# A hybrid GLA / differential-attention step on one core: order of the vector and scalar queues at the two FFN entries and in the output projection

**Profiler page.** One profiled execution on the slowest core, in us unless ns is written; L12 is line 12 of the kernel. 1 busy time (PEld: TensorE's weight loads), 2 busy tenths in 40 slices (PEclk: granted clock), 3 DMA queues, 4 the chain that ended last, 5 costly groups with the idle time before them and its releaser, 6 DMA issues.

```text
span 1672.3 us, 28352 instructions
## 1 busy us (share of the span) xinstructions
PE 1621.5 (97%) x10988; PEld 1521.8 (91%) x10988; DVE 1173.8 (70%) x2033; ACT 845.3 (51%) x1460; POOL 97.4 (6%) x147
## 2 busy tenths in 40 slices
PE   6999999998999999999999999998989999999997
PEld 4878788798999999999989999998889999999997
DVE  5546465688857758767767787787898588586775
ACT  4634525366424525334547777786664254252443
POOL 1211110200000000000000000000000000000000
PEclk9999999999999999999999999999989999999998
DMA  9544453532433423332322222213122232232312
GB/s 320 165 158 139 126 191 113 190 94 74 122 108 102 120 75 87 121 92 92 99 69 79 64 76 64 69 55 120 56 76 70 83 96 72 74 89 64 102 40 87
DMA packets 230393, 171.06 MB, mean 102 GB/s; under 512 B 10643, under 2 KB 210998, under 8 KB 230262
## 3 DMA queue, kind: packets, MB, share of 16 engines
q1 hardware_dynamic: 216182, 120.37, 25.0%
q0 software_dynamic: 14080, 48.90, 8.6%
HBM read 160.32 MB, written 4.72 MB: 99 GB/s over the span
## 4 chain that ended last, share of the span: by engine, by line
PE 92%; DVE 4%; ACT 1%; issue 1%; DMA 1%; SPq 0%; POOL 0%; DVEq 0%; ACTq 0%; POOLq 0%
PE acc L833 45%; PE acc L1215 26%; PE side L1215 4%; PE side L1394 2%; PE side L1439 1%; PE acc L1439 1%; PE side L868 1%; PE work L1368 1%; DVE x L2663 1%; PE work L868 1%; PE side L1055 1%; PE acc L1037 0%; PE acc L868 0%; PE side L1037 0%; PE acc L1089 0%
## 5 line engine op out<-in xcount | busy, mean ns | idle before, releaser
L833 PE MATMUL acc<-h_hi,w_hi 128*128 128x320 f32 x1006 | 244.0, 324 | 6.5 <-DVE x L2663 2.0
L833 PE MATMUL acc<-h_lo,w_hi 128*128 128x320 f32 x1006 | 232.1, 312 | 0.0
L833 PE MATMUL acc<-h_hi,w_lo 128*128 128x320 f32 x1006 | 230.9, 311 | 0.0
L833 PEld LDWEIGHTS acc<-h_hi,w_hi 128*128 128x128 f32 x1006 | 166.4, 191 | 33.3 <-issue 23.1
L2663 DVE SCALAR_TENSOR_TENSOR x<-acc,mods,x 128x320 f32<-128x320 f32 (+2 forms) x249 | 94.1, 433 | 130.5 <-PE acc L833 130.3
L833 PEld LDWEIGHTS acc<-h_lo,w_hi 128*128 128x128 f32 x1006 | 171.1, 191 | 0.0
L833 PEld LDWEIGHTS acc<-h_hi,w_lo 128*128 128x128 f32 x1006 | 170.9, 191 | 0.0
L1215 PE MATMUL acc<-ax_hi,ff_hi 128*128 128x322 f32 x528 | 166.8, 316 | 0.8 <-issue 0.7
L1215 PE MATMUL acc<-h_hi,w_hi 128*128 128x322 f32 x616 | 167.3, 313 | 0.0
L1215 PE MATMUL acc<-ax_hi,ff_lo 128*128 128x322 f32 x528 | 165.1, 313 | 0.0
L1215 PE MATMUL acc<-ax_lo,ff_hi 128*128 128x322 f32 x528 | 165.1, 313 | 0.0
(11 more groups left out here) (461 smaller groups left out, 3622.6 us busy)
## 6 DMA issues: line engine op xcount, KB each, us to landing
a_raw<-in_w_ada_dram POOLq DMA_DIRECT2D x80, 512.0 KB, 6.2
ff_raw<-in_w_ffn_gate_dram SPq DMA_DIRECT2D x88, 256.0 KB, 3.4
ff_raw<-in_w_ffn_up_dram SPq DMA_DIRECT2D x88, 256.0 KB, 4.4
w_raw<-in_w_gla_in_dram SPq DMA_DIRECT2D x24, 512.0 KB, 3.8
ff_raw<-in_w_ffn_down_dram SPq DMA_DIRECT2D x32, 384.0 KB, 3.4
w_raw<-in_w_diff_qkv_dram SPq DMA_DIRECT2D x24, 512.0 KB, 4.0
ff_raw<-in_w_ffn_down_dram SPq DMA_DIRECT2D x32, 320.0 KB, 3.2
a_left<-in_w_ada_dram SPq DMA_DIRECT2D x8, 512.0 KB, 9.6
```

The costliest lines, as they stand in the source:

```text
L833: mm = pe.matmul(out[:, s, 0:HALF + s * more], w[:, k * P:(k + 1) * P], a(k)[:, s * HALF:(s + 1) * HALF + s * more], start=(k == 0 and n = ...
```

**Old kernel.**

- median of 3 runs: 1668.7 us (1667.73 to 1671.55)
- the profiled execution: 1674.09 us
- its span, first to last instruction: 1672.3 us
- mean granted TensorE clock: 0.986
- PE busy: 1621.5 us (97%)
- DVE busy: 1173.8 us (70%)
- ACT busy: 845.3 us (51%)
- PE waits for c22 at the two entries: 9.1 us (2 times)

**Computes.**

```python
xs = xs + ms[2] * os_                                    # os_ ends in @ w_gla_out or @ w_diff_out
hs = rmsnorm(xs, g_ffn_norm[i]) * (1 + ms[4]) + ms[3]    # x / sqrt(mean(x*x) + 1e-6) * g
xs = xs + ms[5] * ((jax.nn.silu(hs @ wg) * (hs @ wu)) @ wd)
```

**Modification.** In `ffn_begin` of ACT, the high parts of P4 and P3 of tile 0 and the Ln table come ahead of the kept P6, and the high parts of P7 and P6 of tile 1 ahead of the Ln of the variance; a one-element Silu is added at the end. In `ffn_begin` of DVE, the low parts of P3 (tile 0) and P7 (tile 1) and the sums T13 and T2 of tile 1 come ahead of the variance, and `c22_scaled` and `gate_scaled` of tile 0 ahead of the work for tile 2. In `ffn_period` of DVE, c12 of tile 1 moves from the head of tile 2's turn to the middle of tile 1's. In `out_projection`, `late(0, 2)` moves ahead of the low part of unit 8, the squares of tiles 0 to 3 behind `scaled_x` of tile 5, and the first adding of squares behind the operands of tile 3.

```diff
             def ffn_begin(layer, n, m):
 
-                kept(layer, 0, "P6")
                 weight_hi(layer, 0, "P4")
                 weight_hi(layer, 0, "P3")
                 act.activation(small[:, 56:57], ones[:, 0:1], ACT.Ln)
+                kept(layer, 0, "P6")
+                weight_hi(layer, 1, "P7")
+                weight_hi(layer, 1, "P6")
                 act.wait_ge(var_ready, n)
                 act.activation(rstd[:, 0:T], var[:, :], ACT.Ln).then_inc(ln_ready, 1)
-                weight_hi(layer, 1, "P7")
-                weight_hi(layer, 1, "P6")
                 kept(layer, 1, "P1")
                 weight_hi(layer, 1, "P2")
                 weight_hi(layer, 1, "P5")
                 act.wait_ge(ln_ready, m + 1)
                 act.activation(rstd[:, 0:T], rstd[:, 0:T], ACT.Exp, scale=-0.5).then_inc(y0_ready, 1)
                 kept(layer, 1, "P6")
+                act.activation(small[:, 56:57], ones[:, 0:1], ACT.Silu)
...
                 split_hi(*out_unit(8), OUT_KT[8])
                 scaled_x(3, 0, x_updated(0))
                 operand_hi(1, "a11", 0)
-                square(0)
                 scaled_x(3, 1, x_updated(1))
...
                 split_hi(*out_unit(9), OUT_KT[9])
-                square(1)
                 scaled_x(3, 3, x_updated(3))
                 operand_hi(1, "a11", 3)
                 operand_hi(1, "s3", 2)
-                square(2)
                 scaled_x(3, 4, x_updated(4))
                 operand_hi(1, "s3", 3)
+                scaled_x(3, 5, x_updated(5))
+                square(0)
+                square(1)
+                square(2)
+                operand_hi(1, "s2", 0)
                 square(3)
-                scaled_x(3, 5, x_updated(5))
-                operand_hi(1, "s2", 0)
                 square(4)
...
             def ffn_begin(layer, n, m):
 
                 weight_lo(layer, 0, "P4")
+                weight_lo(layer, 0, "P3")
+                weight_sum(layer, 1, "T13")
+                weight_sum(layer, 1, "T2")
+                weight_lo(layer, 1, "P7")
                 variance(n, var[:, :])
-                weight_sum(layer, 1, "T13")
                 c11(layer, 0)
+                weight_lo(layer, 1, "P6")
                 c22(layer, 0)
-                weight_lo(layer, 0, "P3")
-                weight_sum(layer, 1, "T2")
-                c21(layer, 0)
-                weight_lo(layer, 1, "P7")
-                weight_lo(layer, 1, "P6")
                 weight_lo(layer, 1, "P2")
                 weight_lo(layer, 1, "P5")
+                c21(layer, 0)
                 weight_sum(layer, 1, "T4")
                 newton_step(m, var[:, :], rstd[:, 0:T], sq_acc[:, :])
                 dve.wait_ge(newton, 3 * m + 3)
                 c12_scaled(layer, 0)
+                c22_scaled(layer, 0)
+                gate_scaled(layer, 0)
                 weight_lo(layer, 2, "P1")
                 weight_sum(layer, 2, "T13")
                 weight_lo(layer, 2, "P7")
-                c22_scaled(layer, 0)
-                gate_scaled(layer, 0)
...
                 if i > a:
-                    if i > 1:
+                    if i > 2:
                         c12_scaled(layer, i - 1)
                     hidden(layer, i - 1)
...
                 if i + 1 < b:
                     weight_lo(layer, i + 1, "P5")
+                if i == 1:
+                    c12_scaled(layer, 1)
                 if i + 2 < b:
                     weight_lo(layer, i + 2, "P1")
...
                 late(0, 0)
                 late(0, 1)
+                late(0, 2)
                 split_lo(*out_unit(8))
                 late(1, 0)
-                late(0, 2)
                 operand_sums(1, 0)
...
                 operands(1, 2)
+                operands(1, 3)
                 add_squares(3, 1)
-                operands(1, 3)
                 add_squares(3, 2)
                 sixth()
```

**Forecast.** PE, busy 97% of the span, bounds the kernel. Output projection 0.0, layer 0 +0.2, layer 1 +1.0 to 1.9 give +1.2 to +2.1, taken as +1.6: 1668.7 + 1.6 = 1670.3 us; eight-in-ten range 1666.5 to 1674.0.

**Outcome.** Change in run time: +0.3%.

| | before | after |
|---|---|---|
| median of 7 runs each | 1668.7 us (1667.73 to 1672.81) | 1674.73 us (1674.45 to 1675.68) |
| the profiled execution | 1674.09 us | 1674.72 us |
| its span | 1672.3 us | 1672.6 us |
| mean granted clock | 0.986 | 0.988 |

The ratio is 1.003, with a 95% interval of 1.0021 to 1.004: slower by about 0.3%. A second measurement, beside 33 runs of the kernel before (median 1672.53), gave 1.0018 (1.0008 to 1.0028). The forecast was 1670.3, a change of +1.6 us (0.1%), and its range ended at 1674.0: the median lies 0.7 us above that end, while by the ratio (1.003 of 1668.7 is 1673.7) the time lies just inside it. Between the two profiled executions lie 0.6 us only, where the sum had +1.6. The medians lie 6.0 apart. That gap is the matter of the experiments.

The account below looks back on a forecast made before the run.

Parts of the forecast that it names:

- The entries up to the variance, layer 0: Layer 0 entry: moved pieces fill DVE's 3.78 us hole, kept P6 keeps 0.5 us cover, variance stays at 391.2.
- The same in layer 1: Layer 1 entry: kept P6 comes behind the table load, so P5 of tile 0 starts 2.0 us later, unhidden.
- From the variance to P3 of tile 1: Both entries: Newton's step comes earlier, Silu's load gives the lead back; c22 1.0 us earlier in layer 0, +1.1 in layer 1.
- The rival *Faster: Both entries: Silu's load doesn't hold DVE, P3 of tile 2 comes 3.2 us early each; 1662.3 us, chance 0.10.
- Behind P3 of tile 1: Both entries: DVE waits some 3 us before c12, delaying P5 of tile 2; layer 0 +0.2, layer 1 +1.0 to +1.9.
- the forecast's two cases: P3 of tile 2 in layer 0: +0.2 us with the clock low as now, -1.2 with it never low.
- The output projection: Unit 8 starts 1.04 us earlier, DVE waits 1.65 us for the square; net 0.0 us, 0.7 either way.
- The rival Slower: Clock falls at one more place, such as behind P6 of tile 0 in layer 1; put at 1673 us, chance 0.23.
- the last one of the sum: Whole kernel: profiled execution becomes 1675.7; the same 5.4 us difference to the median is set, giving 1670.3 us.
- The lower end of the range, 1666.5: Whole kernel: low end of the eight-in-ten range, for the clock never low; that case's own change was -1.7 us.
- the +1.0 to 1.9 us of layer 1: P3 of tile 2 in layer 1 comes later: +1.0 with the clock low for 7.8 us, +1.9 with 5.2 us.
- that rival: Kept P6 of layer 1 and Silu in both entries: each load holds ACT twice its row; 1674.1 us, chance 0.03.

Follow-up runs that it names:

- the first trace: The first profiled execution of the unchanged kernel before, 1674.1 us.
- the quick one: The kernel before measured once more, unchanged; its profiled execution is the quickest of its twelve runs, 1667.71 us.
- the two halves: The kernel before with the new output projection alone, ratio 1.0001; the changed kernel with the output projection of before, so the FFN entries alone, ratio 1.0001.

**Why the prediction was right or wrong.**

**The entries up to the variance, layer 0: right.** The hole is filled, the kept P6 costs nothing (0.52 us of cover are left ahead of it, 0.5 forecast), and the variance stands where it stood.

**The same in layer 1: the mechanism was right, its weight was not.** The kept P6 does come later behind the table load, and by itself this moves P5 by 2.0 us, as the step said (1218.31 against 1216.29, the entry of layer 1 taken back). But "on the path of PE, which nothing hides" failed: waits for c22 and for low parts behind it take the 2.0 us up, and the time does not change (0.9976 against 0.9977). In the changed kernel itself the clock, low behind P6, makes PE late for P5 anyway. And DVE's four moved pieces were costed in layer 0 alone, where their cover is named; in layer 1 the hole is 0.58 us, the variance comes 3.2 us later behind the low part of P4, and putting the kept P6 alone back brings nothing.

**From the variance to P3 of tile 1: right.** The Newton step 3.0 us earlier, the lead given back at Silu's load, c22's wait 3.41 and 3.42 where "about 3.5" was forecast. The rival *Faster* did not come: DVE does wait behind Silu's load (2.14 us). Its price was too high as well: without that load the time falls by 3.5 us, not by 8, and by 6.4 with c12 moved back too.

**Behind P3 of tile 1: right in kind.** c12's hole is 3.14 us (3 forecast), P5 of tile 2 waits as said. The term's size in layer 0 was +0.2, and -1.2 with the clock never low. The stage shows +0.7 against the first trace and +1.1 against the quick one, but it is not one number: four profiles with this entry have 144.06, 144.07, 143.03 and 142.53 us, at a clock of 0.83, 0.83, 0.91 and 1.00 over 405 to 425, where three with before's entry have 143.0 to 143.5. So the 1.5 us between the first and the last of them fit the 1.4 between the forecast's two cases, and +0.2 lies inside the spread.

**The output projection: right row by row, and level over the runs, in part by luck.** 1.67 us for 1.65, 0.90 for 1.0, 2.49 for "2 us before P6"; alone it measured 1.0001 (0.9991 to 1.0012), where 0.0 was forecast. But the 0.0 us was made against a stage of before in which the clock had fallen, and the 0.49 us by which DVE waited for PE there went with that fall: in the quick execution DVE does not wait, the same adding is 2.0 us earlier, and the new projection is 2.4 us late at this place.

**The rival Slower happened**, at the very place that it named: the clock falls behind the wait ahead of P6, to a mean of 0.81 to 0.91 over 18 us, in all seven profiles with the new squares, and in none of the others. Its price is not shown: the new projection alone brings this fall and is level with before.

**The step that failed** is the last one of the sum: "it lies 5.4 us above the median of the runs, for which I set the same difference". 1675.7 for the profiled execution was 1.0 us from what was measured. But the changed kernel's profiled execution lies on its median (1674.72 and 1674.73), so nothing came off; and the 5.4 us were in large part the low median of a few runs: against the 1672.5 of 33 the first profiled execution lies 1.6 us up. From that base the same sum gives 1674.1, where 1674.9 was measured. Set against a median the change costs 2.4 us (33 runs) to 6.0 (7 runs). The lower end of the range, 1666.5, does not quite follow from the sum either (1668.7 - 1.7 is 1667.0), but nothing hangs on it.

**That +1.6 lies near the +2.4 is in part luck.** Most of it was the +1.0 to 1.9 us of layer 1, put down to the kept P6, and taking that back gave nothing. What the runs show in its place are the one-element Silu (3.5 us, some 0.3 of them outside the span) and c12's place (2.4 us), less the gain that the rest of the change brings: without the two it is faster than before (0.9981). Nor did every stage behave: between the two profiled executions the start is 0.97 us shorter, the stretch to unit 8 with the first portion of layer 1 only 0.14 us longer, and the end 1.2 us longer, which was in no term.

**The price of a table load** agreed with the row: 399.53 + 1.28 is 400.81, and the next instruction starts at 400.83. The drain of 1.38 us that the Trainium skill (ScalarE: Activation LUTs, What ACT_TABLE_LOAD costs) adds to each switch is not seen in any of these rows, so that rival falls.

What stays open is why the two halves lose together what neither loses alone, and why the changed kernel has no quick runs. Its time does not go with the mean clock as that of before does: its eleven runs have 0.986 to 0.992, among them 1674.58 us at 0.986 and 1673.76 at 0.992. The mean over these runs, of the clock as listed to three digits, is 0.9886, and that of the 33 runs of before beside them is 0.9886 too, while the mean times are 1674.9 and 1671.8 us. So a lower mean clock is not what sets the changed kernel apart there. PE's listed waits add up to 42.7 and 42.9 us in its two profiles, against 40.2 and 41.4 in the two of before. No run here held the clock.

**What to carry to other kernels.**

Before a profiled execution is taken as the base of a sum, compare its time with the runs, and if it is off, find in which stage; a term worked out against a disturbed stage is worth as much as the disturbance. A median of three runs is a draw too, when one program spreads over 6.8 us. A piece moved into a hole has to find that hole at every place where the code runs: one routine served both layers here, and only one of them had it (an earlier Exp happened to pay for it). A table loaded ahead of time stands in its queue like any work, so put it where nothing behind it is waited for.

**What was not expected of the hardware.**

The one-element Silu goes with more time outside the span as well. In all 52 runs of the four kernels with it (it runs twice in the program) the time is 2.05 to 2.18 us longer than the span, in the runs of all the others 1.72 to 1.85 us; no row shows where. And the same program spreads over 6.8 us, in step with the clock: in twelve runs of before the mean granted clock was 0.992 at 1667.7 us and 0.986 at 1674.0.
